# The modulation rows of a mixer, each computed in two halves at other places of its turn

**Trace summary.** One profiled execution on the slowest core, in us unless ns is written; L12 is line 12 of the kernel. 1 busy time (PEld: TensorE's weight loads), 2 busy tenths in 40 slices (PEclk: granted clock), 3 DMA queues, 4 the chain that ended last, 5 costly groups with the idle time before them and its releaser, 6 DMA issues.

```text
span 4874.2 us, 56813 instructions
## 1 busy us (share of the span) xinstructions
PE 4641.1 (95%) x23084; PEld 3687.5 (76%) x23084; DVE 2526.4 (52%) x4391; ACT 1836.9 (38%) x2759; POOL 190.5 (4%) x354
## 2 busy tenths in 40 slices
PE   7999988999988999999999999898999999989999
PEld 4877666878877778888888888476788888766887
DVE  4655554337898666754444543543443443357442
ACT  4656433233336532323223422453332322356321
POOL 0000000000000011110000000000000000000000
PEclk9999989999999999999999999998999999989999
DMA  4222214323437765644333333121333333311332
GB/s 165 63 77 76 89 61 156 95 84 124 140 107 204 217 192 182 193 146 122 118 117 113 92 95 92 57 70 40 95 99 92 98 96 94 127 38 36 95 94 84
DMA packets 269651, 528.17 MB, mean 108 GB/s; under 512 B 149116, under 2 KB 149380, under 8 KB 268752
## 3 DMA queue, kind: packets, MB, share of 16 engines
q1 hardware_dynamic: 109584, 390.22, 25.7%
q0 software_dynamic: 28320, 97.63, 6.2%
q10 hardware_dynamic: 131488, 36.70, 2.9%
HBM read 465.96 MB, written 58.52 MB: 108 GB/s over the span
## 4 chain that ended last, share of the span: by engine, by line
PE 87%; DVE 6%; DMA 2%; ACT 2%; issue 2%; POOL 0%; SPq 0%; DVEq 0%; ACTq 0%; POOLq 0%
PE bank L221 26%; PE bank L222 26%; PE bank L223 26%; PE bank L1377 1%; PE bank L1932 1%; DVE arena L2038 1%; PE bank L1960 1%; DVE arena L1602 1%; PE bank L1837 1%; DMA arena<-in_wf_dram 1%; PE bank L1944 1%; DMA gates_dram<-arena 1%; DMA arena<-in_ada_w_dram 1%; PE bank L772 0%; PE bank L791 0%
## 5 line engine op out<-in xcount | busy, mean ns | idle before, releaser
L221 PE MATMUL bank<-r,r 128*128 128x512 f32 (+2 forms) x5792 | 2278.6, 393 | 61.3 <-DVE r L203 17.7
L222 PE MATMUL bank<-r,r 128*128 128x512 f32 (+2 forms) x5792 | 2256.2, 390 | 0.0
L223 PE MATMUL bank<-r,r 128*128 128x512 f32 (+2 forms) x5792 | 2255.6, 389 | 0.0
L203 DVE TENSOR_TENSOR r<-arena,r 128x1024 fp32r<-128x1024 f32 (+1 forms) x703 | 846.8, 1207 | 975.4 <-ACT r L193 974.5
L221 PEld LDWEIGHTS bank<-r,r 128*128 128x128 f32 x5792 | 1099.2, 190 | 319.7 <-issue 75.4
L222 PEld LDWEIGHTS bank<-r,r 128*128 128x128 f32 x5792 | 1098.7, 190 | 234.7 <-issue 6.0
L223 PEld LDWEIGHTS bank<-r,r 128*128 128x128 f32 x5792 | 1098.1, 190 | 235.2
L193 ACT ACTIVATE r<-arena 128x1024 fp32r<-128x1024 f32 (+1 forms) x703 | 728.7, 1040 | 1255.4 <-PE bank L223 1214.5
L1618 DVE SCALAR_TENSOR_TENSOR arena<-bank,arena 128x512 f32<-128x512 f32 x256 | 188.6, 748 | 172.8 <-PE bank L223 172.6
L1794 DVE TENSOR_TENSOR arena<-arena,bank 128x512 f32<-128x512 f32 x88 | 60.6, 689 | 214.8 <-PE bank L223 208.9
L1470 ACT ACTIVATE r<-arena 128x512 fp32r<-128x512 f32 x128 | 81.0, 633 | 237.0 <-DVE arena L1652 237.0
(11 more groups left out here) (321 smaller groups left out, 3136.3 us busy)
## 6 DMA issues: line engine op xcount, KB each, us to landing
arena<-in_pu_dram SPq DMA_DIRECT2D x128, 512.0 KB, 3.7
arena<-in_pv_dram SPq DMA_DIRECT2D x128, 512.0 KB, 3.7
arena<-in_wf_dram SPq DMA_DIRECT2D x64, 512.0 KB, 4.3
gates_dram<-arena ACTq DMA_DIRECT2D x8, 4096.0 KB, 24.3
arena<-gates_dram POOLq DMA_DIRECT2D x128, 256.0 KB, 3.0
arena<-in_ada_w_dram SPq DMA_DIRECT2D x48, 512.0 KB, 4.5
arena<-in_f1g_dram SPq DMA_DIRECT2D x44, 512.0 KB, 3.6
arena<-in_f1u_dram SPq DMA_DIRECT2D x44, 512.0 KB, 3.6
```

Of the source, the lines that this page charges most:

```text
L203: dve.e.tensor_tensor(lo[:, 0:w], raws[n % NRAW][:, 0:w], hi[:, 0:w].bitcast(F32), ALU.subtract).then_inc(s_lo, 1)
L221: pe.e.matmul(o, l[0], r[0], start=start, stop=False)
L222: pe.e.matmul(o, l[0], r[1], start=False, stop=False)
L223: return pe.e.matmul(o, l[1], r[0], start=False, stop=stop)
```

**Old kernel.**

- time, median of 3 runs: 4875.65 us (4867.89 to 4878.11)
- profiled execution: 4876.0 us, span 4874.2 us
- TensorE busy: 4641.1 us (95%)
- VectorE busy: 2526.4 us (52%)
- ScalarE busy: 1836.9 us (38%)
- chain that ended last: TensorE 87%, VectorE 6%, DMA 2%, ScalarE 2%, issue 2%
- DMA arena<-in_ada_w_dram: 48 loads of 512.0 KB, 4.5 us from issue to landing
- row matmul, line 375: 192, 592 ns median each

**Task.**

```python
mod = jnp.split((silu_c @ ada_w[l] + ada_b[l])[:, None, :], N_MOD, axis=-1)
mod_c = jnp.split((silu_cc @ ada_w[l] + ada_b[l])[:, None, :], N_MOD, axis=-1)
...
def step(state, inp):                                   # chunk_gla, per direction
    q_i, k_i, v_i, bl = inp
    o_inter = jnp.einsum("bhck,bhkv->bhcv", q_i, state)
    state = jnp.exp(bl)[:, :, 0, :, None] * state + jnp.einsum("bhsk,bhsv->bhkv", k_i, v_i)
    return state, o_inter
...
y = on * jax.nn.silu(gate)                              # gated_head_norm
```

**Change tried.** Each row is computed in two halves of two `ada_w` pieces. The first half stands behind the first direction's chunk products and in front of the first gate's projection, the second behind the second direction's chunk products (for GLA in front of the second gate's projection). The order of the weights, of the banks and of the splits on ScalarE and VectorE follows.

```diff
-        def pe_mod_row(pe, b, bank):
-            for q4 in range(4):
+        def pe_mod_row(pe, bank, half):
+            for q2 in range(2):
                 w = pe_weight(pe)
                 for j in range(2):
-                    k = 2 * q4 + j
+                    k = 4 * half + 2 * q2 + j
                     g = 32 * (k % 4)
-                    t = pe.e.matmul(bank[g:g + 32, :], silc[:, 2 * k:2 * k + 32], w[:, 512 * j:512 * j + 512], start=k < 4,
-                                    stop=k > 3)
+                    t = pe.e.matmul(bank[g:g + 32, :], silc[:, 2 * k:2 * k + 32], w[:, 512 * j:512 * j + 512], start=half == 0,
+                                    stop=half == 1)
                 t.then_inc(s_used, 1)
@@ order of banks and weights
+                if d == 0 and j >= 4:
+                    in_ring(("mr", j), s_row, j + 1)
+                if j >= 4:
+                    mod_used[j] = weights([I["ada_w"][j, 2 * d + q2] for q2 in range(2)], True)
                 if d < nv[j]:
                     in_ring(("g", j, d), s_sg, cv[j] + d + 1)
-            for v in range(nv[j]):
-                wat["g", j, v] = weights([I["wf"][WF["hg" if j < 8 else "gg"] + (j if j < 8 else 2 * (j - 8)) + v]])
-            if j >= 4:
-                in_ring(("mr", j), s_row, j + 1)
-                mod_used[j] = weights([I["ada_w"][j, q4] for q4 in range(4)], True)
+                    wat["g", j, d] = weights([I["wf"][WF["hg" if j < 8 else "gg"] + (j if j < 8 else 2 * (j - 8)) + d]])
@@ pe_core2, behind the chunk products of direction d
+                if j >= 4:
+                    pe_mod_row(pe, pe_bank(pe, "mr", j) if d == 0 else bank("mr", j), d)
                 if d < nv[j]:
                     pe_proj(pe, 1, KT, hl, pe_bank(pe, "g", j, d))
@@ pe_mixer
                 pe_core2(pe, j)
-                if j >= 4:
-                    b = pe_bank(pe, "mr", j)
-                    pe_mod_row(pe, j, b)
@@ act_core2
             for v in range(nv[j]):
-                act_high(act)
+                act_high(act, 3 if j >= 4 else 1)
@@ act_mixer
                 if j >= 4:
-                    act_high(act, 4)
+                    act_high(act, 2 * (2 - nv[j]))
                     act_mod_row(act, j, bank("mr", j))
@@ dve_core2, in front of the state updates of direction d
-                if d < nv[j]:
-                    dve_low(dve)
+                dve_low(dve, (d < nv[j]) + 2 * (j >= 4))
@@ dve_mixer
                 dve_core2(dve, j)
-                if j >= 4:
-                    dve_low(dve, 4)
```

More of the change, by code:

```diff
@@ L458, in pe_first @@
                 pe.wait_ge(s_row, b - 1)
-                pe_mod_row(pe, b, banks[2 + b % 2])
+                for half in range(2):
+                    pe_mod_row(pe, banks[2 + b % 2], half)
                 if b:
```

**Effect.** New time over old: 1.0043, so close to no change.

| | before | changed |
|---|---|---|
| time, median of 6 runs | 4875.24 us (4867.89 to 4881.15) | 4894.57 us (4891.57 to 4906.84) |
| ratio | | 1.0043, 95% interval 1.0033 to 1.0053 |
| profiled execution | 4876.0 us | 4906.84 us, span 4905.0 us |
| TensorE, VectorE, ScalarE busy | 4641.1, 2526.4, 1836.9 us | 4658.1, 2525.1, 1838.6 us |
| turns 8 to 11, length and granted clock | 236.76 us, 0.91 | 266.46 us, 0.87 |

The changed kernel is 0.43% slower. Such a loss, of over 0.2%, had been given a chance of 0.25. Its profiled execution is the slowest of the six, some 12 us above their median.

A forecast was written before the change was run, and what follows sets the result against it. TensorE's waits were held to end with the weight ring's four landing buffers. Turns 4 to 6 gave -5.4, turn 7 +3.7, turns 8 to 10 +1, -1, -2, turn 11 +8.5: about +5 us, 4880 us, range 4863 to 4893.

The forecast's parts named there:

- Such a loss, of over 0.2%: Whole kernel: the case that the change makes it slower by over 0.2%; chance 0.25.
- this wait goes: Turns 4 to 6: next weight lands under the gate's 5.5 us projection; about 1.8 us each come back, -5.4.
- The course of turn 11: Turn 11: no decays to hide behind; output product ends near 792.5, its squares before started at 783.99; +8.5 us.
- the path in turns 8 to 11: Turns 8 to 10: decays set the pace, +1, -1, -2 us; turn 11: nothing to hide behind, +8.5.
- the decays on VectorE: Turns 8 to 10: decays on VectorE set the pace, so the turns change by +1, -1, -2 us.
- the output product, which comes behind those updates: Turn 11: second states end near 788 and the output product near 792.5.
- Turn 7: Turn 7: output product waits for the states, which get three splits in front of them; +3.7 us.
- The strongest way to the other side: Turns 4 to 11: updates wait less for splits, weight waits fall away in most turns, some 25 us; 4850 us.
- A rival that fell: Experiments' rival B, turns 8 to 11: output product's bank waits for the row's copy, 4 to 5 us each; no chance given.

**Why the prediction was wrong.**

The forecast was 4880 us, no change, in a range of 4863 to 4893; measured were 4894.57 us, 19.3 us above before where +5 was summed.

**The main cause of the outcome.** The change puts splits of later weights (VectorE's part of turning a landed weight into a high and a low part) in front of each direction's seven state updates on VectorE, for which TensorE waits twice in a turn: before the second direction's chunk products and before the output product. With the updates put back in front of the splits, on VectorE alone, the kernel took 4863.26 us, 31 us less than the changed kernel and 0.22% faster than before. TensorE's waits for state updates in the four late turns (8 to 11) were 5.5 us before and 38.2 us after. ScalarE and VectorE take their work strictly in order here, so a split whose weight has yet to land holds up everything behind it: VectorE was idle 7.33 us in turn 8 and 7.71 in turn 11 in front of such a split, although from 578.06 us on in turn 8 and 791.20 in turn 11 the chunk products were there and the updates behind the split could have run. The Trainium skill says of these queues, in "PSUM — Partial Sum Buffer" under "Engine vs sequencer instructions", that they are "strict FIFO". The trace agrees.

**What was right.** Before the change TensorE waited for the next weight behind the row, 6.2 us in turn 4. The forecast was that this wait goes, but that only about 1.8 us of it come back in each of turns 4 to 6, because the next projection's bank then waits for the state updates. That is the path that the trace shows (a wait of 3.10 us for the updates in turn 5), and 1.0 to 3.6 us came back. The course of turn 11 was right up to the output product. Taken from the turn's chunk products, which start 15.06 us later in the trace after, the forecast had the first updates start at 771.4, the second gate's projection end at 783, the last split end at 784.6 and the second updates end at 788; measured, with 15.06 taken off, 770.2, 784.0, 785.1 and 788.8.

**The step that failed: the path in turns 8 to 11.** The forecast gave these turns +1, -1, -2 and +8.5 us, +6.5 in all. They took 29.7 us more in the changed kernel's trace and 25.0 in that of a variant with the same time (the row's copy moved ahead on ScalarE). Two things were wrong.

First, in turns 8 to 10 the decays on VectorE were said to set the pace. That holds only for the start of the first updates. Behind them the second updates waited for a split of a landing weight, as in turn 11, and TensorE for them. Instead of +1, -1 and -2 these turns took 5.6 to 6.5, 2.3 to 4.7 and 3.4 to 4.4 us more.

Second, the output product, which comes behind those updates, was priced too short: from 788 to 792.5 in turn 11, 4.5 us. It took 6.7 us in turn 11 before the change already (777.06 to 783.73 us) and 6.7 us with the waits filled; behind its wait it took 8.1, 9.5, 8.9 and 8.2 us in turns 8 to 11, 34.6 us in all. The forecast doesn't say what it counted for the product in turns 8 to 10; at 4.5 us each the four would be 18 us, and the 16.6 us between would be most of the 23.2 us by which these turns were missed. Before the change the product's length cost nothing, for it ran while ScalarE worked through three splits in front of the row's copy, which TensorE's next step needs. In turn 11 before the change the product's last group and the copy stood like this:

```profile
782.64 1.09 PE L791 MATMUL bank<-arena 128*64 128x256 f32 x8
783.51 0.58 ACT L389 ACTIVATE arena<-bank 128x512 f32<-128x512 f32 x1
```

The change ends that cover and puts the product on the path behind the updates.

**The term that was missing: the clock.** The sum priced a wait of TensorE at its length. But work behind a wait of 4 to 5 us ran at half rate: 3.75 us for chunk products that take 1.92, 1.91 for a part of the output product that takes 1.02, and in turn 11 the granted clock in those stretches was 0.74 and 0.80. Those are stretches partly at the lower of its two levels, 1.2 GHz, and partly at 2.4. With 9 or 8 matmuls of no use in each wait, the clock there was 1.00, turns 8 to 11 took 252.19 us instead of 266.46 (261.73 in the variant's more ordinary trace), and the kernel 4887.17 instead of 4894.57. The Trainium skill describes this in "TensorE: Matmul & The Clock Gate", in the part on the HAM clock gate: the array falls to 1.2 GHz when it idles and comes back to 2.4 when kept busy. The rows agree. Against the kernel before, which has such stretches too, the same matmuls of turns 8 to 11 took 11.1 us more in the changed kernel's trace and 4.6 us more in the variant's; the rest, 18.6 and 20.4 us, is idle time of TensorE.

**Turn 7** was forecast at +3.7 us, for three splits in front of the updates. Its output product did start 3.8 us later within the turn, but the clock in the 21 us behind it was 0.69 instead of 0.87, and the turn took 7.4 us more. With the updates in front of the splits it still took 83.42 us against 78.04, at a clock of 0.65 there, although TensorE had then been idle for 7.86 us, hardly more than the 7.09 before the change (9.16 in the changed kernel). So the length of the wait alone does not tell how long the work behind it is slow.

**The strongest way to the other side** was named as 4850 us, if the updates do not wait for the splits. They did wait in the change as made. Where they do not, by an edit on VectorE alone, the time is 4863.26 us: the direction was right, the size of 25 us was about twice what came (10 to 12 us).

**A rival that fell.** That the loss comes from the row's copy on ScalarE, on which the output product's bank now depends. With the copy moved ahead the kernel took 4893.99 us, as the change does. Its wait is real but short, 5.5 us in four turns, measured where the updates come first, and hidden behind the longer one in the change as made.

**Left open.** What besides the length of a wait decides how long the slow clock lasts, which is about half of turn 7's loss in the changed kernel and more of it where the updates come first; and how large the clock's part is in the changed kernel's median, since two traces give 11.1 and 4.6 us.

**What to carry to other kernels.**

When a load moves earlier, look at where its follow-up work (here a split) has to be issued: on an engine that works in order it belongs behind whatever another engine is already waiting for (in front of it, it cost 31 us here), above all where its own input has yet to land. When a wait is removed, list what ran in its shadow with its full length, as the trace before shows it, for that becomes the path. And price a wait of TensorE of several microseconds at more than its length, from rows that show how the same matmuls run behind such a wait.

**What the runs showed of the hardware.**

The clock's cost behind a wait was larger than expected: the chunk products of one direction took 1.92 us in full stride and 3.75 us behind 4.7 us of idleness. With fillers, the longest of the waits left in turns 8 to 11 in front of the output product was 2.6 us, and in turn 11 the granted clock behind both waits was 1.00; in turn 9 a part of the output product still took 1.75 us instead of 1.02. A float32 matmul of 128x256 took 0.43 to 0.45 us in a row of 16 (7.17 and 6.91 us), twice what had been reckoned: the profile counts 32 instructions for these 16 matmuls, so a row's duration divided by its count is half of what one such matmul of the program takes.
